# Norm borders of a two-block transformer: token means by one wide matmul, root and inverse on 128x512, and an MLP opening that takes two pairs together

**Profiler page.** The page is one execution under the profiler, slowest core; times in us unless marked ns, Lnnn a source line. Parts: engine busy times, 40 slices in busy tenths (PEclk is TensorE's granted clock), DMA queues, the critical chain, the costliest instruction groups (busy, mean ns, idle before and its releaser), DMA issues. The chain is left out here.

```text
span 2318.5 us, 26700 instructions
## 1 busy us (share of the span) xinstructions
PE 2231.1 (96%) x9844; PEld 1497.5 (65%) x9844; DVE 1220.5 (53%) x2803; ACT 519.2 (22%) x1188; POOL 41.5 (2%) x49
## 2 busy tenths in 40 slices
PE   8999999999999999999999999999999999999986
PEld 4444688888887555558888888854669544444332
DVE  5455676657766356676655667668555311111103
ACT  4333223230002244441333100112232100000001
POOL 0000000000000000000000000000000010010100
PEclk9999999999999999999999999999998999999998
DMA  9455224534433211113544534411032799999996
GB/s 358 174 199 200 73 73 150 211 149 175 188 145 118 73 55 55 31 71 145 191 173 153 210 146 175 189 73 73 1 124 95 314 427 427 427 426 423 428 426 256
DMA packets 46419, 452.07 MB, mean 195 GB/s; under 512 B 7560, under 2 KB 8840, under 8 KB 21456
## 3 DMA queue, kind: packets, MB, share of 16 engines
q1 hardware_dynamic: 39440, 436.04, 47.3%
q0 software_dynamic: 6240, 12.17, 1.4%
q10 hardware_dynamic: 608, 2.14, 0.2%
HBM read 443.36 MB, written 17.87 MB: 199 GB/s over the span
## 5 line engine op out<-in xcount | busy, mean ns | idle before, releaser
L1404 PE MATMUL ps<-big,ring 128*128 128x256 f32 x768 | 186.0, 379 | 0.6 <-PE ps L1319 0.6
L3301 PE MATMUL ps<-big 128*64 128x512 f32 (+1 forms) x416 | 172.9, 605 | 7.0 <-ACT big L3362 5.0
L1319 PE MATMUL ps<-hT,ring 128*128 128x256 f32 x768 | 178.6, 381 | 0.0
L1319 PEld LDWEIGHTS ps<-hT,ring 128*128 128x128 f32 x768 | 144.6, 190 | 23.7 <-ACT hT L452 4.6
L1404 PEld LDWEIGHTS ps<-big,ring 128*128 128x128 f32 x768 | 145.6, 190 | 21.0 <-issue 1.4
L584 PE MATMUL ps<-hT,ring 128*128 128x512 f32 x336 | 151.7, 600 | 0.0
L3301 PE MATMUL ps<-ring,big 128*64 128x512 f32 (+1 forms) x336 | 135.7, 600 | 9.6 <-ACT big L3362 6.6
L2333 PE MATMUL ps<-hT,ring 128*128 128x512 f32 x320 | 140.7, 594 | 2.7 <-DVE big L2715 1.7
L1216 DVE SCALAR_TENSOR_TENSOR ring<-ring,tmp 128x1024 f32<-128x1024 f32 x112 | 136.3, 1218 | 0.0
L1404 PE MATMUL ps<-oT 128*128 128x256 f32 x512 | 120.8, 379 | 2.1 <-DVE oT L1583 2.1
L1319 PE MATMUL ps<-oT 128*128 128x256 f32 x512 | 115.8, 379 | 0.0
(11 more groups left out here) (557 smaller groups left out, 3899.1 us busy)
## 6 DMA issues: line engine op xcount, KB each, us to landing
ring<-in_stream SPq DMA_DIRECT2D x98, 2048.0 KB, 8.7
big<-in_up SPq DMA_DIRECT2D x18, 2048.0 KB, 22.9
ring<-in_down SPq DMA_DIRECT2D x17, 2048.0 KB, 22.5
ring<-in_gate SPq DMA_DIRECT2D x15, 2048.0 KB, 23.1
big<-in_gate SPq DMA_DIRECT2D x10, 2048.0 KB, 20.6
big<-in_down SPq DMA_DIRECT2D x8, 2048.0 KB, 22.4
ring<-in_up SPq DMA_DIRECT2D x6, 2048.0 KB, 19.2
oT<-in_up SPq DMA_DIRECT2D x5, 2048.0 KB, 28.5
```

Of the source, the lines that this page charges most:

```text
L1319: ins = pe.matmul(place(i, name), a[:, k, :], b[:, k, :], start=(k == 0), stop=(k == 3))
L1404: ins = pe.matmul(m.ps[:, bank[name], q * H:(q + 1) * H], a[:, q * P:(q + 1) * P], b, start=(first and q == 0), stop=(final and q == 1))
L3301: ins = pe.matmul(out[a:z, :], left[:, k * P + a:k * P + z], bufs[j][:, k * width + c * 512:k * width + (c + 1) * 512], start=(k == 0), st ...
```

**Old kernel.**

| what | value |
| --- | --- |
| median of 3 runs | 2315.82 us (2313.41 to 2320.67) |
| span of the profiled execution | 2318.5 us |
| TensorE busy | 2231.1 us, 96% |
| VectorE busy | 1220.5 us, 53% |
| ScalarE busy | 519.2 us, 22% |
| mean DMA rate | 195 GB/s |
| chain of waits: TensorE line 3301 (experts) | 14% of the span |

**Task.**

```python
def rms_norm(x, g):                      # 512 tokens, 1024 features, float32
    y = x * lax.rsqrt(jnp.mean(x * x, axis=-1, keepdims=True) + 1e-6)
    return y * g
for layer in range(2):                   # first block
    h = rms_norm(x, attn_norm[layer]) * (1 + sc_a) + sh_a
    x = x + gt_a * attention(h)          # differential, then sparse attention
    h = rms_norm(x, mlp_norm[layer]) * (1 + sc_m) + sh_m
    x = x + gt_m * (jnp.square(jax.nn.relu(h @ w1)) @ w2)
x = rms_norm(x, final_norm)
h = rms_norm(x, norm_mix_g) * (1 + sc) + sh     # second block
x = x + g_m * hybrid_mixer(h)
h = rms_norm(x, norm_ffn_g) * (1 + sc_f) + sh_f
x = x + g_f * hierarchical_moe(h)
return rms_norm(x, final_norm_g)
```

**Modification.** The squares become the moving operand of a 128x128 matmul whose stationary operand holds 1/1024 everywhere, so the mean of each token lands on every partition, as 128x512; no spread is needed. Root (in PSUM) and inverse (into the SBUF tile rs) run on 128x512. The scaling reads rs in place of PSUM. The weights of the border that needs two norms are folded into the stationary operand, and the final norm of the first block is made inside the mixer, by five mean matmuls, a root and an inverse of its own. In the residual stage the mean of the summed squares is issued ahead of the last P3 product. In the MLP opening the two pairs take each tile together, and VectorE makes s1 before it waits for the last shifted tile. Late squares of the MLP have a buffer each.

```diff
+def mean_rows(pe, out, weight, sq, start, stop):
+    return pe.matmul(out, weight, sq, start=start, stop=stop)
+def root_rows(act, out, mean, floor):
+    return act.activation(out, mean, ACT.Sqrt, bias=floor[:, 0:1])
 # scale_rows
-            dve.scalar_tensor_tensor(out[:, k, :], m.xT[:, k, :], m.gain[:, 8 * j + k:8 * j + k + 1], m.ps[:, 7, :],
+            dve.scalar_tensor_tensor(out[:, k, :], m.xT[:, k, :], m.gain[:, 8 * j + k:8 * j + k + 1], m.rs[:],
                                      ALU.mult, ALU.mult).then_inc(scaled, 1)
 # phase_residual, TensorE
+                    if p == 3:
+                        pe.wait_ge(freed, 5)
+                        square_means(0)
                     product("P3", p, s4, b22)
-                pe.wait_ge(freed, 5)
-                token_sums(0)
                 pe.wait_ge(sqd, 7)
-                token_sums(6)
-                keep_busy(m, pe, 2, 3)
+                square_means(6)
+                keep_busy(m, pe, 2, 2)
                 pe.wait_ge(sqd, 8)
-                token_sums(7)
-                pe.wait_ge(added, 8)
-                keep_busy(m, pe, 2, 3)
-                pe.wait_ge(inverse, 1)
-                spread_rows(m, pe, m.ps[:, 7, :], m.st[:, 0:NT])
+                square_means(7)
+                keep_busy(m, pe, 2, 6)
 # phase_residual, ScalarE and VectorE
-                act.activation(m.st[:, 0:NT], m.ps[:, 0, 0:NT], ACT.Sqrt, bias=m.eps[:, 0:1], scale=1.0 / D).then_inc(rooted, 1)
+                root_rows(act, m.ps[:, 0, :], m.ps[:, 0, :], m.eps).then_inc(rooted, 1)
-                dve.reciprocal(m.st[:, 0:NT], m.st[:, 0:NT]).then_inc(inverse, 1)
+                c1.link(dve.reciprocal(m.rs[:], m.ps[:, 0, :]))
 # phase_mlp, TensorE, opening
-                for i in range(2):
-                    a11, a12, a21, a22 = quarters(*pairs[i])
-                    if i:
-                        pe.wait_ge(scaled_ok, 1)
-                    product(i, "P1", a11, b11, 0)
-                    product(i, "P2", a12, b21, 4)
+                for k in range(KT):
+                    pe.wait_ge(h_ok, k + 1)
+                    for i in range(2):
+                        a = quarters(*pairs[i])[k // 4]
+                        ins = pe.matmul(place(i, ("P1", "P2")[k // 4]), a[:, k % 4, :], m.hT[:, k, 0:H],
+                                        start=(k % 4 == 0), stop=(k % 4 == 3))
+                        if k % 4 == 3:
+                            ins.then_inc(prod, 1)
 # phase_mlp, VectorE, opening
                 scale_rows(m, dve, outs, hs)
-                dve.wait_ge(hs, KT)
-                dve.sem_inc(scaled_ok, 1)
+                dve.wait_ge(m.full[chunk1(0)[0]], chunk1(0)[1])
+                dve.tensor_tensor(s1, a21, a22, ALU.add).then_inc(chn, 1)
                 dve.wait_ge(h_ok, KT)
-                c1.link(dve.tensor_tensor(t1, b12, b11, ALU.subtract))
+                dve.tensor_tensor(t1, b12, b11, ALU.subtract).then_inc(chn, 1)
+                dve.wait_ge(chn, 1)
+                dve.tensor_tensor(s2, s1, a11, ALU.subtract).then_inc(s12_ok, 1)
+                dve.wait_ge(chn, 2)
                 dve.tensor_tensor(t2, b22, t1, ALU.subtract).then_inc(t_ok, 1)
-                sums_a(*pairs[0])
+                dve.tensor_tensor(a21, a11, a21, ALU.subtract).then_inc(s3_ok, 1)
 # phase_mlp, the end
                 for j in range(4, 8):
                     pe.wait_ge(sqd, j + 1)
-                    token_sums(sq1.at(j), m.ones[:, 0:2] if inner is None else factors[:, order[j], :], False, j == 7
-                               ).then_inc(summed, 1)
+                    f = order[j]
+                    mean_rows(pe, m.ps[:, 7, :], m.mean[:] if inner is None else factors[:, f:f + 1].to_broadcast([P, P]),
+                              sq1.at(j), False, j == 7).then_inc(summed, 1)
-                keep_busy(m, pe, 0, 3)
-                pe.wait_ge(inverse, 1)
-                spread_rows(m, pe, m.ps[:, 7, :], m.st[:, 0:NT])
+                keep_busy(m, pe, 0, 6)
-                dve.reciprocal(m.st[:, 0:NT], m.st[:, 0:NT]).then_inc(inverse, 1)
+                c2.link(dve.reciprocal(m.rs[:], m.ps[:, 7, :]))
 # phase_mix
-                spread_rows(m, pe, m.ps[:, 6, :], m.st[:, NT:2 * NT]).then_inc(x_spread, 1)
-                keep_busy(m, pe, 5, 3)
+                mean_rows(pe, m.ps[:, 6, :], m.mean[:], squares.acc, True, False)
+                for j in range(4, 8):
+                    ins = mean_rows(pe, m.ps[:, 6, :], m.mean[:], squares.at(j), False, j == 7)
+                ins.then_inc(x_spread, 1)
+                act.wait_ge(x_spread, 1)
+                root_rows(act, m.ps[:, 6, :], m.ps[:, 6, :], m.eps).then_inc(x_spread, 1)
+                c1.link(dve.reciprocal(m.ps[:, 6, :], m.ps[:, 6, :]))
```

More of the change, by code:

```diff
@@ L296, in _ @@
                 dve.memset(m.eps2[:], EPS * EPS).then_inc(m.go, 1)
-                dve.wait_ge(m.go, 3)
+                dve.memset(m.mean[:], 1.0 / D).then_inc(m.go, 1)
+                dve.wait_ge(m.go, 4)
                 c1.link(dve.memset(rb[:, 512:640], NEG))
@@ L340, in _ @@
                 ins.then_inc(cond_in, 1)
-                pe.wait_ge(m.go, 3)
+                pe.wait_ge(m.go, 4)
                 pe.wait_ge(bias_sb, 3)
@@ L352, in _ @@
                 spread_rows(m, pe, m.ps[:, 7, :], m.st[:, 0:NT])
[L355 to L377, removed]
 class Squares:
     def __init__(self, m, first):
-        self.acc = m.hT[:, first + 2, :]
-        self.last = m.hT[:, first + 1, :]
-        self.at = lambda j: self.acc if j == 0 else m.hT[:, first + j % 2, :]
+        self.acc = m.hT[:, first + 2, :] if first else m.tmp[:, 1536:2048]
+        self.late = [m.big[:, T * j:T * (j + 1)] for j in range(4)]
+        self.at = lambda j: self.acc if j == 0 else m.hT[:, first + j % 2, :] if j < 4 else self.late[j - 4]
 def square_rows(m, act, sq, scale, j, freed, sqd, tile=None):
@@ L997, in phase_residual @@
             "c21_ok", "c22_ok"))
-        added, sqd, freed, summed, rooted, inverse, chn = (sem(x) for x in ("added", "sqd", "freed", "summed", "rooted", "inverse", "chn"))
+        added, sqd, freed, summed, rooted, chn = (sem(x) for x in ("added", "sqd", "freed", "summed", "rooted", "chn"))
         spread, normed, active = sem("spread"), sem("normed"), sem("active")
@@ L1028, in product, with square_means @@
                     ins.then_inc(prod, 1)
[L1030 to L1034, removed]
+                def square_means(j):
+                    mean_rows(pe, m.ps[:, 0, :], m.mean[:], square_at(j), j == 0, j == 7).then_inc(summed, 1)
                 for n in range(spread_first, spread_first + 4):
@@ L1233, in position @@
         if i < 2 and name in ("P1", "P2"):
-            return 2 * i + int(name[1])
+            return 2 * (name == "P2") + i + 1
         if i < 2:
@@ L1258, in phase_mlp @@
     cres = m.rs[:]
-    factors = m.tmp[:, 1024:1040].rearrange("p (f c) -> p f c", c=2)
-    either = m.tmp[:, 1040:1044].rearrange("p (f c) -> p f c", c=2)
-    sums_at = m.ps[:, 7, 0:2 * NT].rearrange("p (i c) -> p c i", c=2)
+    factors = m.tmp[:, 1024:1032]
+    floor = m.tmp[:, 1032:1033]
     def chunk2(half, c):
@@ L1287, in phase_mlp @@
             "c22", "flat"))
[L1288 to L1291, removed]
+        squared_ok = sem("squared_ok")
+        added, mod2_done, chn2, sqd, freed, sqd2, freed2, summed, rooted = (
+            sem(s) for s in ("added", "mod2_done", "chn2", "sqd", "freed", "sqd2", "freed2", "summed", "rooted"))
         weighed = sem("weighed")
@@ L1314, in _, with product @@
             def _(pe):
-                def product(i, name, a, b, k0=None):
+                def product(i, name, a, b):
                     for k in range(4):
-                        if k0 is not None:
-                            pe.wait_ge(h_ok, k0 + k + 1)
                         ins = pe.matmul(place(i, name), a[:, k, :], b[:, k, :], start=(k == 0), stop=(k == 3))
@@ L1370, in _ @@
                 pe.sem_inc(m.free[chunk1(7)[0]], 1)
[L1372 to L1378, removed]
                 def products(s, names):
@@ L1431, in _ @@
                         if inner is None:
-                            token_sums(sq1.acc, m.ones[:, 0:2], True, False)
+                            mean_rows(pe, m.ps[:, 7, :], m.mean[:], sq1.acc, True, False)
                         else:
@@ L1435, in _ @@
                             pe.wait_ge(weighed, 1)
-                            token_sums(sq1.acc, either[:, 0, :], True, False)
-                            token_sums(sq2.acc, either[:, 1, :], False, False)
+                            mean_rows(pe, m.ps[:, 7, :], floor.to_broadcast([P, P]), sq1.acc, True, False)
+                            mean_rows(pe, m.ps[:, 7, :], m.mean[:], sq2.acc, False, False)
                 for name in ("P1", "P6", "P5", "P7", "P2", "P4", "P3"):
@@ L1485, in _ @@
                         act.wait_ge(added, j + 1)
-                        if j >= 6:
```

(38 more changed lines are left out.)

**Outcome.** The edit cost 0.90% of the run time.

The changed kernel takes 2338.06 us (median of 6 runs, 2335.44 to 2340.12), the kernel before 2316.06 us (6 runs, 2313.41 to 2322.41): ratio 1.0090, 95% interval 1.0078 to 1.0102, so 20.8 us slower. The forecast was 2316 us, with a range of 2310 to 2323 us.

The account below looks back on a forecast made before the run. TensorE, busy for 96% of the span, was taken to wait on the serial path at five norm borders. Terms summed to 1.8 us lost and 2.1 gained, nothing measurable: 2316 us, range 2310 to 2323.

Parts of the forecast that it names:

- the half clock behind the idle wait: At each border, TensorE idle during the inverse drops to half clock: about 2 us a border, 2326 us; slower chance 0.12.
- The price of the inverse: On VectorE at the norm borders, the inverse on 128x512 was estimated at 3.35 us, 3.2 more than before.
- The length of the new border: From last square to scaling: mean 0.6, root 0.63, inverse 3.35, barrier 0.45, together 5.03 us.
- a mean of 0.6: In the new border path, the matmul making the mean of the squares was put at 0.6 us.
- The push of the last P3 product: In residual stages, the mean issued ahead delays the last P3 product and the last square by 0.6 us.
- The gain of the MLP opening: In each MLP opening, one VectorE weight sum of 0.68 us moves into the wait for the last shifted tile: 0.7 gained.
- The mixer's own root and inverse: In the mixer, the second inverse was claimed to fall where VectorE waits 6.14 us for TensorE.

**Why the prediction was wrong.**

The prediction was "no measurable change", 2316 us; the kernel became 20.8 us slower. The main cause is the inverse on 128x512. It takes 3.36 us on VectorE in place of 0.18, at five borders where the next stage waits for it, and TensorE, which stands idle for some 3.34 us behind its own idle products, then works partly at half clock behind the border. Four runs show it. Put alone into the kernel before, such an inverse cost 20.4 us (ratio 1.0088). With that kernel's TensorE kept at idle products meanwhile, it cost 14.4 us (1.0062). In the changed kernel, more idle products alone (17 in place of 6) cut the loss from 20.8 to 10.9 us. With root and inverse made by one ScalarE operation of 0.69 us, the rest of the change was 6.3 us faster than before (0.9973). The last two steps put the idle wait at 9.9 us and the wide root and inverse at 17.2 us, each with some 5 us either way, an estimate from the runs' intervals.

Two steps of the prediction failed. It left the half clock behind the idle wait out of its sum, as a rival whose side had a chance of 0.12, and the clock cost 9.9 us. And it took the mean for one matmul instruction of 0.6 us, where it is two, and the root waits 1.22 us for them.

**The price of the inverse was right.** The prediction put it at 3.35 us, from the two smaller inverses of the old kernel (178 ns on 128x4, 453 ns on 128x48); the trace has 3,357 ns. The Trainium skill, "VectorE: DVE Perf Modes", section "First, the fixed hardware budget", says that VectorE makes a reciprocal by an iterative divide with a repeat count of 8. The trace agrees in kind: an addition on 128x512 takes 0.68 us here, a fifth of it.

**The length of the new border was wrong: 5.03 us forecast, 5.88 to 6.18 measured.** The border is the time from the last square's end to the first scaling of the next stage. The term that failed is "a mean of 0.6". The profile's row of a 128x512 matmul gives the mean of one instruction, 594 ns, but a float32 product is two of them: 1.13 us busy, and 1.22 us from the last square's end to the start of the root (1.44 behind the MLPs). The root took 0.66 us (0.63 forecast), the barrier 0.61 to 0.91 (0.45 forecast, from no row). Over five borders the forecast was 0.7 us less than before, and measured were 4.3 us more.

**The push of the last P3 product was too small for the same reason.** In a residual stage the mean of the early squares now stands ahead of the last Strassen product. It pushes that product back by 0.86 us (the mean starts at 1098.76, the product at 1099.62 in the second of these stages) instead of 0.6, so by 2.6 us for three stages instead of 1.8.

**The gain of the MLP opening, put at 0.7 us for each MLP, was right in its mechanism and lost to the clock.** One of VectorE's sums moved into a wait. At full clock, with TensorE kept busy, the first product that needs these sums starts 9.20 us behind the scaling instead of 10.15, a gain of 0.95. In the changed kernel it starts 11.35 and 10.40 us behind, a loss of 1.2 and 0.25, because the 16 opening instructions and the 32 behind them run partly at half clock and TensorE is late instead of VectorE.

**The mixer's own root and inverse were priced only by VectorE's idle time there.** That VectorE waits for TensorE held: it still waits 4.20 us behind its second wide inverse. But the mixer's five means are ten instructions ahead of its products on TensorE, which bounds that stretch: from the scaling to the first reading of the mixer's products it is 17.84 us before, 20.67 after, and 19.09 with TensorE kept busy, so 1.25 us stay with TensorE at full clock, and the rest is clock.

**The clock was named as the way to the other side, and that way was taken.** The prediction gave it 2 us a border and 2326 us. It cost 9.9 us by the two ratios, as much as that; what was wrong is the chance, and the serial sum it was laid on. The row that bears on it was there: the old kernel's borders behind the MLPs already ran their spread at half clock, 1.92 us instead of 1.11. The runs show what idle time brings at the first MLP's opening: behind 3.34 us of idle its 16 instructions took 3.75 us, behind 0.89 us they took 2.02. The Trainium skill, "TensorE: Matmul & The Clock Gate", section "What's actually happening", says that a monitor gates the clock by how busy TensorE has recently been, between two levels only. The runs agree.

At full clock the corrected terms are 4.3 (borders) + 2.6 (P3) - 1.9 (openings) + 1.25 (mixer) = 6.3 us, against 10.9 measured with TensorE kept busy (7.0 to 14.8). The traces place the difference. Take how much later than in the kernel before the same VectorE and ScalarE instructions start, ahead of a border and again some tens of us behind it. By this the five borders with their openings add 14.5 us in the changed kernel, 5.0 with TensorE kept busy, and take away 7.9 with the one ScalarE operation: 9.5 us of clock, and 12.9 us of root and inverse. Most of the rest with TensorE kept busy lies where the code is the same: three spells of half clock, at 789, 1697 and 1728 us (the last longer than the one that the kernel before has there), each make what follows 1.7 us later, and the start of the kernel is 1.4 us later, while the last stage gives 1.6 us back. So the 5.0 us at the borders are the part of the 10.9 that the traces tie to the change.

**What to carry to other kernels.**

An operation whose time goes by the elements along a partition should meet its data before they are spread: 128 partitions that all hold the same 512 means invert each of them 128 times, for 3.36 us instead of 0.18, and one ScalarE operation of 0.69 us for root and inverse avoided it. A wait of one engine is also priced in the clock of the other: fill the matmul engine's idle time to the end of the wait (the loss fell from 20.8 to 10.9 us here), and ask of each lengthened wait what runs behind it. When a matmul's time is read from a profile, count the instructions of one product before multiplying.

**What was not expected of the hardware.**

The half clock also appears far behind the borders. In the changed kernel the sparse attention, whose code is the same, has two such spells, at 789.0 and 816.3 us, each with five instructions where nine ran before, and each makes what follows 1.7 us later; a third comes in the mixer at 1550 us. In the sparse attention the run with TensorE kept busy has one of them, the run with the ScalarE operation and the kernel before have none. But the run with the ScalarE operation has one in the mixer too, at 1532 us, and the kernel before has one at 262 us that the changed kernel lacks. The Trainium skill, "TensorE: Matmul & The Clock Gate", section "What's actually happening", says that the number of slow products varies from run to run of the same kernel. No run here was repeated with a profile, so whether these spells are caused by the change or by its timing stays open.
